# One layer of attention, delta-rule recurrence and routed experts: group norm on four rows, products moved between chunks and tiles, another row order in a weight matrix

## The chip, the cores and the metric

The kernel runs on one core of a Trainium2 chip. Five engines work side by side, each with its own instruction stream: TensorE (PE, with its weight loads shown as PEld), VectorE (DVE), ScalarE (ACT), GpSimd (POOL) and SyncE (SP, which issues most transfers). They wait for each other by semaphores. The metric is the device time of one launch in microseconds; the time given for a kernel is the median of its runs, and one execution more is profiled. All arithmetic is in 32-bit floats; one product of the program stands in the trace as two passes.

## What is computed

A block for 512 tokens of width 1024: a modulated norm, one input projection, two mixing branches (attention with low-rank keys, and a delta-rule recurrence per head), gates, an output projection, and a mixture of 32 experts of which each token takes two. Cut to what the change touches:

```python
def _rwkv7_branch(...):
    ...
    _, y = lax.scan(_rwkv7_step, state0, xs)
    mean = jnp.mean(y, axis=-1, keepdims=True)              # 8 heads of 64
    var = jnp.mean(jnp.square(y - mean), axis=-1, keepdims=True)
    y = ((y - mean) * lax.rsqrt(var + GN_EPS)).reshape(b, s, RWKV_WIDTH) * lnx_w + lnx_b
    bonus = jnp.sum(r_h * k_h * r_k, axis=-1, keepdims=True) * v_h
    out = (y + bonus.reshape(b, s, RWKV_WIDTH)) * g
def _hybrid_layer(...):
    mod = jax.nn.silu(c) @ w_ada + b_ada                    # six rows of 1024
    shift1, scale1, gate1, shift2, scale2, gate2 = jnp.split(mod[:, None, :], 6, axis=-1)
    ...
    gate_a, gate_b = jnp.split(jax.nn.sigmoid(gate_logits), 2, axis=-1)
    y = (gate_a * o_mla + gate_b * o_rwkv) @ w_out
    x = x + gate1 * _rmsnorm(y, g_post_mix)
    h = _modulate(x, g_pre_ffn, shift2, scale2)
    y = _hier_moe(h, ...)        # act = silu(hf @ w_gate[e]) * (hf @ w_up[e]);  act @ w_down[e]
    return x + gate2 * _rmsnorm(y, g_post_ffn)
```

## The kernel before

Activations lie with features on the 128 partitions and the 512 tokens along the free dimension, so a matrix of width 512 is four blocks j of 128 x 512. All buffers are pieces of one tile called arena, all accumulators are the eight banks of ps. Every accumulation is a job with a name; a table (job_list, line 103) gives each job its bank in the order in which the jobs come round a ring of banks, and a product may start only when the job that had the bank before it has been read out. The order of work on each engine is the order in which its stream is written; nothing is reordered.

The stages, in order: modulation and input norm, projections, attention, preparation of the recurrence, the recurrence, group norm and output gates, the output projection over four token tiles, routing, the experts, the final sum.

The recurrence (line 895) runs over four chunks c of 128 tokens. In each, four sub-blocks b are solved one after the other: right_side (lines 831, 835 and 842), solve (line 853), with score blocks (line 793) and transposes (line 800) between them. Into chunks 0, 1 and 2 eight products of a gate block of the next projection (gate_steps, line 725: one 128 x 128 by 128 x 512 product at a time) are woven, two to a sub-block; chunk 3 has none. chunk_output (lines 868 to 873) closes a chunk; chunks 0 to 2 also make the next state.

Behind the last chunk TensorE's stream is: the four mean products gm (a 128 x 128 matrix that averages over the 64 rows of a head), the gate block gb1_0, the four variance products gv with the same matrix, the gate blocks gb1_1 to gb1_3, then a wait for rwkv_out, the eight output products or0 to or7 (four passes of k each), a wait for mix = 8, and the output projection yo: four token tiles i, two halves n, eight k each. VectorE subtracts the means, adds epsilon to each 128 x 512 variance block, takes four reciprocals of 128 x 512 (line 1667) behind ScalarE's four square roots (line 1238), and for each block multiplies, scales, adds the bonus and multiplies by the gate; rwkv_out is raised once, after the last block. For each or job it makes one block of MIX (lines 1687 and 1689, semaphore mix).

The second half of the modulation (chunks ada8 to ada11 of w_ada) is made on VectorE by a generator, late_step: eight steps for each chunk (line 1354, then seven times line 1357) over a weight block MODW of 2 MB. There is one MODW buffer. SP loads the next chunk into it (line 415) when the chunk before is summed (ada_ready). The first step of a chunk waits for its load. The steps are called from VectorE's stream at fixed places: two behind each of or0 to or3, four behind or6 and or7, eight behind the residual of tile 0 and eight behind that of tile 1. TensorE then sums each chunk over the partitions: ada8 and ada9 (line 621) behind tile 0, ada10 and ada11 (lines 611 and 613) behind tile 2. The residual of tile i is made by lines 1697 to 1707 once tile i is projected.

When tile 3 is projected (yo3_1), SP starts on the weights of the experts: gate and up (line 422, 1 MB each) and down (line 425, 1 MB), into six buffers each. The experts run in 16 pairs; pair m takes the buffers of pair m - 3, so from pair 3 on a load waits for the products of an earlier pair. A down matrix of 256 x 1024 lies on the partitions with row k * 128 + p on partition p, in two runs of 4 KB; a gate or up matrix of 1024 x 256 has rows 8p to 8p + 7 on partition p, one run of 8 KB. VectorE multiplies the two halves of the experts' hidden rows in gated (line 1839), TensorE transposes the result in two blocks of 128 columns (line 1005).

## Time and profile before

| | us |
|---|---|
| median of 3 runs | 999.01 |
| lowest and highest | 997.28 and 1010.24 |
| the profiled execution | 1001.56 |
| its span, first to last instruction | 999.8 |
| PE busy in the span | 837.4 |
| VectorE, ScalarE, GpSimd busy | 406.8, 236.0, 80.9 |

The profiled execution is 2.55 us above the median. A window of the profile gives, for a stretch of the span, each engine's busy time with its number of instructions, the mean clock that TensorE was granted (1.00 is 2.4 GHz, 0.50 is 1.2 GHz), the busy share of the 16 DMA engines, and what they moved. The chain is the work that ended last, followed backwards; "issue" in it is time in which an engine waited for nothing that the profile shows. Busy time alone does not tell what bounds the kernel: the stages have different limits.

### The profile page before, as it was taken

The page shows a single profiled execution, that of the slowest core. Times are in us where ns is not written, and L with a number is a line of the kernel's source. Part 1 is how long each engine was busy: PE and PEld are TensorE (multiplying, and loading weights), DVE is VectorE, ACT ScalarE, POOL GpSimd, SP SyncE. Part 2 cuts the span into 40 slices and gives each one's busy share as a digit, 9 for nine tenths or more (in the row PEclk, how much of TensorE's full clock was granted, in tenths as well). Part 3 has the DMA queues.
Part 4 walks back from the last instruction along what each step waited for, and adds up shares of the span by engine and source line. Part 5 has one row for each costly group of instructions (what it writes and reads, how often), then busy time and mean ns, then how long its engine had stood idle before and what let it go on. Part 6 is the DMA issues. An engine that isn't in the chain of part 4 may idle for free.

```text
span 999.8 us, 9612 instructions
## 1 busy us (share of the span) xinstructions
PE 837.4 (84%) x3579; PEld 415.0 (42%) x3580; DVE 406.8 (41%) x745; ACT 236.0 (24%) x501; POOL 80.9 (8%) x71
## 2 busy tenths in 40 slices
PE   3899999999998999999999789961399787878750
PEld 2443444444443544676764335431144232323210
DVE  1515682564639967322227654546011010101016
ACT  3211024332337300222122002120143131313102
POOL 0000720000004000000000000002211010100000
PEclk9999999999999999999869999975599998989885
DMA  9920626040220242100222442089389999999715
GB/s 349 327 85 6 100 92 244 0 148 0 85 85 0 85 127 62 65 1 1 86 90 79 168 159 93 1 340 411 113 329 415 417 416 417 416 418 417 321 58 220
DMA packets 80628, 181.21 MB, mean 181 GB/s; under 512 B 32973, under 2 KB 36165, under 8 KB 71877
## 3 DMA queue, kind: packets, MB, share of 16 engines
q1 hardware_dynamic: 75508, 172.10, 45.8%
q0 software_dynamic: 4864, 8.42, 2.3%
q8 instruction: 29, 0.48, 0.2%
q14 instruction: 19, 0.15, 0.0%
q10 hardware_dynamic: 208, 0.06, 0.0%
HBM read 175.25 MB, written 13.70 MB: 189 GB/s over the span
## 4 chain that ended last, share of the span: by engine, by line
PE 70%; DMA 10%; SPq 7%; DVE 6%; issue 3%; ACT 2%; POOL 1%; ACTq 1%; POOLq 0%; DVEq 0%
PE ps L598 26%; PE ps L725 11%; DMA arena<-in_w_exp_up 7%; PE ps L714 6%; PE ps L997 6%; SPq L422 5%; PE ps L1016 3%; SPq L425 2%; PE ps L853 2%; PE ps L793 2%; PE ps L764 2%; PE ps L842 1%; PE ps L647 1%; PE ps L835 1%; PE ps L990 1%
## 5 line engine op out<-in xcount | busy, mean ns | idle before, releaser
L598 PE MATMUL ps<-arena 128*128 128x512 f32 (+6 forms) x642 | 276.3, 590 | 15.3 <-issue 5.2
L598 PEld LDWEIGHTS ps<-arena 128*128 128x128 f32 (+3 forms) x642 | 116.3, 190 | 161.5 <-issue 154.8
L997 PE MATMUL ps<-arena 128*64 128x512 f32 x512 | 133.3, 668 | 38.8 <-DMA arena<-in_w_exp_up 36.6
L725 PE MATMUL ps<-arena 128*128 128x512 f32 x256 | 117.5, 602 | 0.0
L997 PEld LDWEIGHTS ps<-arena 128*64 128x64 f32 x512 | 49.5, 153 | 117.7 <-issue 115.1
L1281 ACT ACTIVATE arena<-ps,arena 128x128 f32<-128x128 f32 x128 | 46.3, 467 | 138.9 <-PE ps L990 138.9
L714 PE MATMUL ps<-arena 128*128 128x512 f32 x160 | 73.9, 592 | 0.0
L725 PEld LDWEIGHTS ps<-arena 128*128 128x128 f32 x256 | 46.4, 190 | 50.2 <-issue 48.1
L1016 PE MATMUL ps<-arena 128*64 128x512 f32 x256 | 59.2, 601 | 1.4 <-DVE arena L1841 1.4
L1839 DVE TENSOR_TENSOR arena<-ps,arena 128x256 f32<-128x256 f32 x16 | 6.8, 425 | 104.8 <-ACT arena L1274 104.8
L1841 DVE COPY arena<-ps 128x256 f32<-128x256 f32 x16 | 6.8, 424 | 99.4 <-PE ps L1005 99.4
L1357 DVE SCALAR_TENSOR_TENSOR arena<-arena 128x512 f32<-128x512 f32 x56 | 42.1, 752 | 2.0
L1625 DVE COPY arena<-ps 32x256 f32<-32x256 f32 x32 | 13.5, 420 | 70.9 <-PE ps L835 30.6
L714 PEld LDWEIGHTS ps<-arena 128*128 128x128 f32 x160 | 29.6, 189 | 29.5 <-issue 26.9
L990 PE MATMUL ps<-arena 128*128 128x128 f32 x128 | 17.5, 283 | 27.3 <-DMA arena<-normed_tokens,arena 27.3
L1016 PEld LDWEIGHTS ps<-arena 128*64 128x64 f32 x256 | 19.7, 136 | 29.7 <-issue 29.7
L1135 ACT ACTIVATE arena<-ps,arena 128x128 f32<-128x128 f32 (+3 forms) x32 | 16.9, 527 | 64.1 <-DVE arena L1510 64.0
L532 POOL IOTA arena<- 128x8 int32 x1 | 0.1, 141 | 346.6 <-PE ps L958 346.6
L1210 ACT COPY arena<-ps 32x256 f32<-32x256 f32 x32 | 11.6, 363 | 67.4 <-PE ps L853 33.8
L1845 DVE TENSOR_SCALAR arena<-ps,arena 128x512 f32<-128x512 f32 x16 | 12.0, 751 | 37.3 <-PE ps L1016 37.3
L548 POOL DMA_INDIRECT arena<-normed_tokens,arena x16 | 16.2, 1011 | 133.2 <-PE ps L990 129.3
L990 PEld LDWEIGHTS ps<-arena 128*128 128x128 f32 x128 | 15.1, 146 | 28.2 <-issue 28.2
(313 smaller groups left out, 904.6 us busy)
## 6 DMA issues: line engine op xcount, KB each, us to landing
arena<-in_w_exp_gate SPq DMA_DIRECT2D x32, 1024.0 KB, 19.9
arena<-in_w_exp_up SPq DMA_DIRECT2D x32, 1024.0 KB, 23.4
arena<-in_w_exp_down SPq DMA_DIRECT2D x32, 1024.0 KB, 24.8
arena<-in_w_ada SPq DMA_DIRECT2D x12, 2048.0 KB, 7.9
arena<-in_w_in SPq DMA_DIRECT2D x7, 2048.0 KB, 8.0
arena<-in_x SPq DMA_DIRECT2D x2, 2048.0 KB, 10.9
arena<-in_w_out SPq DMA_DIRECT2D x2, 2048.0 KB, 10.2
arena<-expert_rows SPq DMA_DIRECT2D x4, 1024.0 KB, 8.0
```

Of the source, the lines that this page charges most:

```text
L422: sp.dma_start(WG[s][:, n], I[w][0, bass.ds(e, 1)].rearrange("a (p k) n -> p (a k) n", p=P)).then_inc(sem(landed_sem), 16)
L425: sp.dma_start(WD[s], I["w_exp_down"][0, bass.ds(e, 1)].rearrange("a (k p) n -> p (a k) n", p=P)).then_inc(sem(landed_sem), 16)
L598: mm = T.matmul(o, lhs(k), rhs(k), start=(k == 0), stop=(k == n_k - 1))
L714: mm = T.matmul(b, w[:, k, t * P:(t + 1) * P], h(k), start=(k == 0), stop=(k == ND - 1))
L725: mm = T.matmul(b, w[:, k, t * P:(t + 1) * P], h(k), start=(k == 0), stop=(k == ND - 1))
L764: mm = T.matmul(b[r, kb * P:], V[:, kb, hd * VD:(hd + 1) * VD], PT[:, hd % 2, kb, kb * P:], start=(kb == 0), stop=(kb == NT - 1))
L793: mm = T.matmul(banks[g][:, j * P:(j + 1) * P], src[r, j, c * CH:(c + 1) * CH], AR[r, j, c, a, :], start=True, stop=True)
L990: mm = T.transpose(ps[:, X_BANKS[n], k * P:(k + 1) * P], XG[:, s, (4 * n + k) * P:(4 * n + k + 1) * P], IDENT)
L997: mm = T.matmul(ps[HALF[h], GU_BANK[p], :], HG[:, p, k, HALF[h]], WG[s + h][:, :, k, :], start=(k == 0), stop=(k == ND - 1))
L1016: mm = T.matmul(ps[HALF[h], DN_BANK[n], :], ACTT[:, p, k, HALF[h]], WD[s + h][:, k, n * 512:(n + 1) * 512], start=(k == 0), stop=(k == 1))
L1281: ins = A(HG[:, s, k, :], ps[:, X_BANKS[n], (k % 4) * P:(k % 4 + 1) * P], ACT.Identity, bias=MODB2[:, k:k + 1], scale=MODA2[:, k:k + 1])
L1357: ins = v.scalar_tensor_tensor(a, w[:, k, :], SILC[:, k:k + 1], a, ALU.mult, ALU.add)
```

## The change

Five edits.

1. Gate block gb1_0 moves from behind the means into chunk 3, with its bank (7) from that ring: eight products, two to a sub-block, as in the chunks before.
2. The group norm's variance is made compact. A 128 x 32 matrix IND puts the variances of block j's two heads on rows 32j and 32j + 1 of one bank (job gv), so epsilon, square root and reciprocal run once on 128 x 512 instead of four times. Four products with a 32 x 128 matrix SELC (jobs gr0 to gr3) spread the result to the blocks. VectorE multiplies by that bank, then one instruction does scale and add; GpSimd has added lnx_b to the bonus beforehand. Two more constants are built by eight small VectorE instructions at the start. The gate blocks gb1_1 to gb1_3 lie around gv and gr in pieces of 4, 8 and 12 products.
3. rwkv_out is counted per block, and or0 waits for it per k; yo0_0 waits for mix per k.
4. The steps of ada9 move from behind or6 and or7 to behind the residual of tile 0, so 16 steps stand there; ada8 and ada9 on TensorE move from behind tile 0 to behind tile 1.
5. A down matrix is loaded with rows 2p and 2p + 1 on partition p, one run of 8 KB; gated writes its product in the matching order.

```diff
@@ job_list, last_jobs
-            jobs.append((f"gb0_{c + 1}", RING_G))
+        jobs.append((f"gb0_{c + 1}" if c < NC - 1 else "gb1_0", RING_G))
...
-    jobs = [f"gm{j}" for j in range(NJ)] + ["gb1_0"] + [f"gv{j}" for j in range(NJ)] + ["gb1_1", "gb1_2", "gb1_3"]
+    jobs = [f"gm{j}" for j in range(NJ)] + ["gb1_1", "gv", "gb1_2"] + [f"gr{j}" for j in range(NJ)] + ["gb1_3"]
...
-        jobs += {0: ["ada8", "ada9"], 2: ["ada10", "ada11"]}.get(i, [])
+        jobs += {1: ["ada8", "ada9"], 2: ["ada10", "ada11"]}.get(i, [])
@@ SyncE, load_down
-                sp.dma_start(WD[s], I["w_exp_down"][0, bass.ds(e, 1)].rearrange("a (k p) n -> p (a k) n", p=P)).then_inc(sem(landed_sem), 16)
+                sp.dma_start(WD[s], I["w_exp_down"][0, bass.ds(e, 1)].rearrange("a (p k) n -> p (a k) n", p=P)).then_inc(sem(landed_sem), 16)
@@ GpSimd
+            for j in range(NJ):
+                drained(pool, f"bon{j}")
+                nc.gpsimd.tensor_scalar(BONUS[:, j, :], BONUS[:, j, :], par("lnx_b", j), None, ALU.add).then_inc(sem("bonus"), 1)
...
@@ TensorE
-                gates = gate_steps(f"gb0_{c + 1}", WGB[0], c + 1) if c < NC - 1 else iter(())
+                gates = gate_steps(f"gb0_{c + 1}", WGB[0], c + 1) if c < NC - 1 else gate_steps("gb1_0", WGB[1], 0)
...
-            pe.wait_ge(sem("gb1_landed"), 16)
-            gate_block("gb1_0", WGB[1], 0)
+            gates = itertools.chain(*(gate_steps(f"gb1_{t}", WGB[1], t) for t in range(1, 4)))
+            for _ in range(4):
+                next(gates)
+            b = fill("gv")
             for j in range(NJ):
                 pe.wait_ge(sem("y_sq"), j + 1)
-                project(f"gv{j}", lambda k: BOM, lambda k: T1[:, j, :], 1)
-            for t in range(1, 4):
-                gate_block(f"gb1_{t}", WGB[1], t)
+                mm = T.matmul(b[SUB * j:SUB * j + SUB, :], IND, T1[:, j, :], start=True, stop=True)
+            mm.then_inc(psum_full[bank_of("gv")], 1)
+            for _ in range(8):
+                next(gates)
+            pe.wait_ge(sem("y_rstd"), 1)
+            for j in range(NJ):
+                r = slice(SUB * j, SUB * j + SUB)
+                project(f"gr{j}", lambda k: SELC[r, :], lambda k: GNR[r, :], 1)
+            for _ in gates:
+                pass
...
-                if i == 0:
+                if i == 1:
                     ada(8)
                     ada(9)
@@ ScalarE
+            take_gate("gb1_0", GB[1][:, 0, :])
             for j in range(NJ):
                 act.wait_ge(sem("y_c"), j + 1)
...
+            act.wait_ge(sem("y_var"), 1)
+            A(GNR, GNR, ACT.Sqrt).then_inc(sem("y_sqrt"), 1)
@@ VectorE
+            v.reciprocal(GNR, GNR).then_inc(sem("y_rstd"), 1)
+            dve.wait_ge(sem("y_rstd"), 1)
+            for j in range(NJ):
+                full(dve, f"gr{j}")
+                v.tensor_tensor(YT[:, j, :], YT[:, j, :], bank(f"gr{j}"), ALU.mult).then_inc(psum_free[bank_of(f"gr{j}")], 1)
...
+                link(v.scalar_tensor_tensor(YT[:, j, :], YT[:, j, :], par("lnx_w", j), BONUS[:, j, :], ALU.mult, ALU.add))
+                v.tensor_tensor(YT[:, j, :], YT[:, j, :], G[:, j, :], ALU.mult).then_inc(sem("rwkv_out"), 1)
...
-                for _ in range((2, 2, 2, 2, 0, 0, 4, 4)[j]):
+                for _ in range((2, 2, 2, 2, 0, 0, 0, 0)[j]):
                     next(late_step)
...
-                    for _ in range(ND):
+                    for _ in range(ND + 8 * (i == 0)):
                         next(late_step)
@@ VectorE, gated
-                v.tensor_tensor(ACTB[:, p, :], ps[:, GU_BANK[p], FF:], SIL[:, p, :], ALU.mult).then_inc(sem("act_ready"), 1)
+                v.tensor_tensor(ACTB[:, p, :].rearrange("t (k q) -> t q k", k=2), ps[:, GU_BANK[p], FF:].rearrange("t (q k) -> t q k", k=2),
+                                SIL[:, p, :].rearrange("t (q k) -> t q k", k=2), ALU.mult).then_inc(sem("act_ready"), 1)
```

TensorE, sub-blocks 0 to 3 of chunk 3, before (line 793 scores, 853 solve, 842 right_side, 800 transposes):

```order
L793 MATMUL ps<-arena 128x128 x8
L853 MATMUL ps<-arena 32x64 x8
L793 MATMUL ps<-arena 128x128 x8
L842 MATMUL ps<-arena 32x64 x8
L853 MATMUL ps<-arena 32x64 x8
L800 MATMUL ps<-arena 128x128 x4
L842 MATMUL ps<-arena 32x64 x8
```

The same place now (line 732 is the gate product, 800 scores, 860 solve, 849 right_side, 807 transposes):

```order
L732 MATMUL ps<-arena 128x512
L800 MATMUL ps<-arena 128x128 x8
L860 MATMUL ps<-arena 32x64 x8
L732 MATMUL ps<-arena 128x512
L800 MATMUL ps<-arena 128x128 x8
L849 MATMUL ps<-arena 32x64 x8
L732 MATMUL ps<-arena 128x512
L860 MATMUL ps<-arena 32x64 x8
L732 MATMUL ps<-arena 128x512
L807 MATMUL ps<-arena 128x128 x4
L849 MATMUL ps<-arena 32x64 x8
```

One gate product stands behind each right_side and each solve.

TensorE behind the last chunk, before (line 598 is project: gm, gv, or and yo; 725 gate blocks; 621, 611 and 613 modulation sums):

```order
L598 MATMUL ps<-arena 128x512 x4
L725 MATMUL ps<-arena 128x512 x8
L598 MATMUL ps<-arena 128x512 x4
L725 MATMUL ps<-arena 128x512 x24
L598 MATMUL ps<-arena 128x512 x48
L621 MATMUL ps<-arena 64x1 x16
L598 MATMUL ps<-arena 128x512 x32
L611 MATMUL ps<-arena 128x512
```

And now (605 gm and gr, 732 gate blocks, 940 gv, 956 or, 966 yo, 628, 618 and 620 modulation sums):

```order
L605 MATMUL ps<-arena 128x512 x4
L732 MATMUL ps<-arena 128x512 x4
L940 MATMUL ps<-arena 32x512 x4
L732 MATMUL ps<-arena 128x512 x8
L605 MATMUL ps<-arena 128x512 x4
L732 MATMUL ps<-arena 128x512 x12
L956 MATMUL ps<-arena 128x512 x32
L966 MATMUL ps<-arena 128x512 x32
L628 MATMUL ps<-arena 64x1 x16
L966 MATMUL ps<-arena 128x512 x16
L618 MATMUL ps<-arena 128x512
```

The gate block is gone from behind gm, gv is four products of 32 rows, gr is new, and 32 yo products (two tiles) now stand ahead of the sums of line 628.

VectorE at the residual of tile 0, with what each instruction waits for, before (lines 1705 and 1707 make the residual, 1354 and 1357 are the steps of a modulation chunk, 1697 begins tile 1):

```order
L1705 SCALAR_TENSOR_TENSOR arena<-ps,arena 128x512 [waits dve_step]
L1707 TENSOR_TENSOR arena<-arena 128x512 [waits psum_free4]
L1354 TENSOR_SCALAR arena<-arena 128x512 [waits psum_full5,modw_landed,x1]
L1357 SCALAR_TENSOR_TENSOR arena<-arena 128x512 [waits dve_step] x7
L1697 TENSOR_TENSOR arena<-arena 128x1 [waits y_ss,ada_ready]
```

The same place now (1736 and 1738, 1387 and 1390, 1728):

```order
L1736 SCALAR_TENSOR_TENSOR arena<-ps,arena 128x512 [waits dve_step]
L1738 TENSOR_TENSOR arena<-arena 128x512 [waits psum_free4]
L1387 TENSOR_SCALAR arena<-arena 128x512 [waits psum_full6,modw_landed,x1]
L1390 SCALAR_TENSOR_TENSOR arena<-arena 128x512 [waits dve_step] x7
L1387 TENSOR_SCALAR arena<-arena 128x512 [waits psum_full7,modw_landed,ada_ready]
L1390 SCALAR_TENSOR_TENSOR arena<-arena 128x512 [waits dve_step] x7
L1728 TENSOR_TENSOR arena<-arena 128x1 [waits y_ss,ada_ready]
```

Two chunks of steps stand where one stood, and the second waits for a load that is issued only when the first is done.

## Rows read from the trace of the kernel before

**Rows 1.** Windows: stretch, length, busy us (instructions) per engine, PEclk, DMA share, GB/s

```profile
486.48:518.82 32.34, 30.31 (x234) 25.00 (x233) 6.13 (x12) 6.39 (x14) 0.00 (x0) 0.58 0.05 15
490.00:492.00 2.00, 2.00 (x15) 1.88 (x15) 0.41 (x1) 0.00 (x0) 0.00 (x0) 0.51 0.00 0
553.45:558.66 5.21, 0.00 (x0) 0.03 (x1) 4.97 (x5) 0.60 (x1) 0.00 (x0) 0.96 0.77 262
558.66:590.56 31.90, 29.21 (x64) 12.73 (x65) 19.79 (x29) 0.00 (x0) 0.00 (x0) 0.95 0.43 154
750.00:925.00 175.00, 144.91 (x646) 60.70 (x644) 17.60 (x33) 43.62 (x110) 21.69 (x22) 0.92 1.02 417
```

**Rows 2.** Timeline of PE in chunks 2 and 3: start us, us, engine, line, operation

```profile
456.78 1.10 PE L831 MATMUL ps<-arena 64*128 64x64 f32 x8
475.20 1.16 PE L793 MATMUL ps<-arena 64*128 64x128 f32 x16
480.42 0.34 PE L889 MATMUL ps<-arena 128*64 128x64 f32 x4
482.67 0.43 PE L868 MATMUL ps<-arena 64*64 64x128 f32 x4 [0.52 <-issue]
486.48 1.10 PE L831 MATMUL ps<-arena 64*128 64x64 f32 x8
```

**Rows 3.** The chain of work that ended last, 517 to 653: start us, us, what

```profile
517.05 0.43 PE ps L873 x3
518.85 3.67 PE ps L598 x8
532.82 20.60 PE ps L725 x48
553.42 5.24 issue
590.56 13.97 PE ps L598 x32
604.53 3.48 PE ps L621 x32
608.01 27.66 PE ps L598 x64
639.17 13.75 PE ps L598 x32
```

**Rows 4.** Timeline of ScalarE and VectorE between the last chunk and or0

```profile
529.48 0.60 ACT L1164 ACTIVATE arena<-ps 128x512 f32<-128x512 f32 x1 [5.10 <-PE ps L725]
531.31 1.28 ACT L1238 ACT_TABLE_LOAD   x1 [1.23 <-DVE arena L1663]
532.61 2.61 ACT L1238 ACTIVATE arena<-arena 128x512 f32<-128x512 f32 x4
552.45 3.35 DVE L1667 RECIPROCAL arena<-arena 128x512 f32<-128x512 f32 x1
```

**Rows 5.** Chain and timeline of the start: products of 32 columns, and the first product

```profile
27.06 1.90 PE ps L639 x16
...
10.54 0.46 PE L628 MATMUL ps<-arena 120*128 120x120 f32 x1 [10.54 <-DMA arena<-rope_inv_freq]
```

**Rows 6.** VectorE at tile 0's residual, and the landing times of line 415's four loads

```profile
610.19 0.69 DVE L1707 TENSOR_TENSOR arena<-arena 128x512 f32<-128x512 f32 x1
610.92 0.49 DVE L1354 TENSOR_SCALAR arena<-arena 128x512 f32<-128x512 f32 x1
611.45 5.48 DVE L1357 SCALAR_TENSOR_TENSOR arena<-arena 128x512 f32<-128x512 f32 x7
...
DMA to landing us min/median/max: 7.6/7.8/7.9
```

**Rows 7.** Windows over the first expert loads, in issue order gate, up, down (columns as Rows 1)

```profile
658.50:661.00 2.50, 0.00 (x0) 0.00 (x0) 2.00 (x5) 1.28 (x3) 0.00 (x0) 0.50 0.99 406
661.00:666.00 5.00, 4.61 (x22) 4.61 (x23) 1.81 (x4) 0.47 (x3) 0.00 (x0) 0.50 1.04 434
668.50:673.50 5.00, 5.00 (x13) 1.35 (x12) 3.00 (x17) 1.55 (x2) 0.00 (x0) 1.00 1.03 425
673.50:676.00 2.50, 2.32 (x6) 0.26 (x4) 0.08 (x1) 0.00 (x0) 0.12 (x1) 1.00 0.98 397
```

More of the change, by code:

```diff
@@ L8 @@
+import itertools
 import math
@@ L227, in layer @@
         MIX = at(80, ND, S)
+        GNR, SELC, IND = at(179, S), at(186, P), at(186.5, SUB)
         XN2, YS, JUNK = at(128, NT, D), at(128, NT, D), at(104, D)
@@ L932, in _ @@
+            for _ in gates:
+                pass
             pe.wait_ge(sem("or_landed"), 16)
-            pe.wait_ge(sem("rwkv_out"), 1)
             for j in range(ND):
-                project(f"or{j}", lambda k: WOR[:, k, j * P:(j + 1) * P], lambda k: YT[:, k, :], NJ)
+                b = fill(f"or{j}")
+                for k in range(NJ):
+                    if j == 0:
+                        pe.wait_ge(sem("rwkv_out"), k + 1)
+                    mm = T.matmul(b, WOR[:, k, j * P:(j + 1) * P], YT[:, k, :], start=(k == 0), stop=(k == NJ - 1))
+                mm.then_inc(psum_full[bank_of(f"or{j}")], 1)
@@ L936, in _ @@
             for n in range(2):
                 pe.wait_ge(sem(f"wo{n}_landed"), 16)
-            pe.wait_ge(sem("mix"), 8)
             for i in range(NT):
                 for n in range(2):
-                    project(f"yo{i}_{n}", lambda k: MIX[:, k, i * P:(i + 1) * P], lambda k: WO[n][:, k, :], ND)
-                if i == 0:
+                    b = fill(f"yo{i}_{n}")
+                    for k in range(ND):
+                        if i == 0 and n == 0:
+                            pe.wait_ge(sem("mix"), k + 1)
+                        mm = T.matmul(b, MIX[:, k, i * P:(i + 1) * P], WO[n][:, k, :], start=(k == 0), stop=(k == ND - 1))
@@ L943, in _ @@
+                    mm.then_inc(psum_full[bank_of(f"yo{i}_{n}")], 1)
+                if i == 1:
                     ada(8)
@@ L1234, in _ @@
                 act.wait_ge(sem("y_sq"), j + 1)
-            take_gate("gb1_0", GB[1][:, 0, :])
-            for j in range(NJ):
-                act.wait_ge(sem("y_var"), j + 1)
-                A(KK[:, j, :], KK[:, j, :], ACT.Sqrt).then_inc(sem("y_sqrt"), 1)
-                act.wait_ge(sem("y_sqrt"), j + 1)
+            act.wait_ge(sem("y_var"), 1)
+            A(GNR, GNR, ACT.Sqrt).then_inc(sem("y_sqrt"), 1)
+            act.wait_ge(sem("y_sqrt"), 1)
             for t in range(1, 4):
```

37 lines of the change are left out of this document (20 added, 17 removed).

## The prediction, written before the changed kernel ran

> **What bounds the kernel now.** I read the windows by stage first, then the chain of waits for the stages that the change touches, then timelines at the places where the chain leaves TensorE. Up to the end of the output projection TensorE sets the time: the chain from 518 to 653 us is one run of products with two holes [rows 3]. The reader should see four losses there. In chunk 3 TensorE is busy nearly all the time but its clock is 0.58 on average, and the fall comes at 490 [rows 1]: chunk 3 is the only chunk without gate products. At 553.42 TensorE stands 5.24 us, because VectorE is still at the last of four reciprocals of 3.35 us each [rows 3, 4]. Behind that hole the clock was low for a while: 64 passes took 29.21 us, where 64 passes of the same shape take 27.66 later [rows 1, 3]. And between the end of that stretch and 590.56 lie 2.7 us, in which VectorE sums a modulation chunk before it finishes mix [rows 1, 3]. The experts are another stage. From 750 to 925 the DMA engines are full (share 1.02, 417 GB/s) and TensorE is not (144.91 of 175 us) [rows 1]: there bytes and their rate decide, and work on VectorE (17.60 us of 175) is free.
>
> **The change part by part.** Stretches are measured from the trace of the one profiled execution, 1001.56 us, 2.55 above the median.
>
> *Chunk 3.* In chunk 2 the stretch from the first right side to the first product behind the last gate product is 456.78 to 480.42, 23.64 us, with eight gate products in it and the clock full [rows 2]. Chunk 3 now has the same stream less one score block (1.16 us with its overlap, 1.1 from start to start). Starting at 486.48 it would be done at 509.0; the output part took 3.8 us in chunk 2 (482.67 to 486.48) [rows 2], so 512.8. From the last output product to the first mean product were 518.85 - 517.48 = 1.4 us [rows 3]. Now gm0 also waits until ScalarE has taken gb1_0 out of the same bank, a sigmoid of 0.60 us [rows 4] that stands behind the two copies of the chunk: 0.7 with the handover. gm then starts at 514.9 and not at 518.85: **-3.9**. The bounds: at half clock a pass takes 0.86, not 0.43, so eight products of two passes cost 13.7 and nothing is gained back: +14.4, a rival below.
>
> *From the first mean product to the first output-projection product*, before 518.85 to 590.56, 71.7 us [rows 3]. Now TensorE has 8 passes of gm, 48 of gates and 64 of or: 120 at 0.43 (20.60 / 48, 27.66 / 64) [rows 3], 51.7 us, and gv and gr with 8 passes each. For gv the nearest row is the products with 32 output columns at the start, 16 passes in 1.90 us [rows 5]: four ran side by side, so gv takes 1.0; one after the other it would be 3.4. gr has 32 rows of weights and 128 columns; no row has that form; I take half of 3.4, 1.7 (bounds 0.9 and 3.4). Sum 54.4: **-17.3** (bounds -18.1 and -13.2). This counts no wait, so each needs its cover. gv wants the squares, which follow the four means at 0.9 us intervals and are done before the four gate products ahead of gv end, 6.9 us after gm began. gr wants the reciprocal: from the end of gv (7.9) one add of 0.7, a table load of 1.28, a root of 0.65, a reciprocal of 3.35 [rows 4] and some 0.5 of handovers, so 14.4; the eight gate products end at 14.8. That is a margin of 0.4 us only, and a longer chain would show as a wait of that size. or0 wants the blocks: VectorE needs 0.69 + 0.78 + 0.69 and handovers, 2.25 a block [rows 6], from 15.7 to 24.8; TensorE is there at 26.9. So the 5.24 us hole, the slow clock behind it (1.6) and the 2.7 us before yo0 are gone; the last since no modulation steps stand behind or6 and or7 and the per-k wait needs mix 8 only 6 us into yo0_0.
>
> *The output projection*, before 590.56 to 652.92, 62.4 us without a wait [rows 3]. This is where the change pays. Let yo0 start at 0. VectorE ends the residual of tile 0 at 610.88 - 590.56 = 20.3, as before [rows 3, 6], and only then sums ada9: 610.92 to 616.93, 6.0 us [rows 6], so 26.4. MODW is one buffer, so the load of ada10 starts then, and the four such loads landed 7.6 to 7.9 us after issue [rows 6]: 34.2. ada10 is summed at 40.2, the load of ada11 lands at 48.0 (the residual of tile 1, 4 us, is hidden in this wait), and ada11 is ready at 54.0. TensorE has 13.97 + 13.83 + 3.48 + 13.83 + 1.75 = 46.9 us of work up to the sum of ada11: tile 0, tile 1, ada8 and ada9, tile 2, and half of the 3.5 us between 635.67 and 639.17 [rows 3]. It then waits 7.2 us with tile 3 queued behind it; SP's expert loads wait for tile 3. Before, ada9 was summed already behind or7, one load earlier. After a hole of 5.24 us the clock cost 1.6 us [rows 1, 3]; I add the same. **+8.8** (bounds: 0, if the chain of two loads were hidden after all, and 11, with the longest landing and twice the clock's loss). What is late next is only the start of the expert stage.
>
> *Down matrices in 8 KB runs.* At 2.5 us a load the first expert loads can be told apart by their order: windows with gate and up matrices, 8 KB runs, show 434 and 425 GB/s, windows with down matrices, 4 KB runs, 406 and 397 [rows 7]. 1.05 MB at 401.5 takes 2.61 us, at 429.5 2.44. Of 32 down loads six are issued ahead of routing and two land behind the last up matrix, so 24 shorten the full stretch: 24 x 0.17, **-4.1** (bounds 0, and -5.6 by the two outer windows). The Trainium skill, "DMA: Bandwidth & Descriptors", section Specifications, puts line rate at runs of 512 B and more; by that rule 4 KB and 8 KB runs move alike and this edit gives 0. The trace differs by 7%, though from windows of 2.5 us whose ends need not be a load's; the rule is kept as a rival.
>
> *Edits at nothing.* Eight small VectorE instructions at the start (at most 0.3 us each, 2 us in all) are covered by the wait of TensorE's first product for a DMA until 10.54 [rows 5]; without that cover, 2 us. The four adds on GpSimd are wanted some 60 us or more after their products: they lie ahead of the chunk loop, and chunk 2 begins at 456.78 [rows 2]; uncovered, 5 us. gated's new write order can cost twice an instruction of 0.4 us in a pair; VectorE is busy a tenth of that stretch [rows 1].
>
> Sum: -3.9 - 17.3 + 8.8 - 4.1 = -16.5. The profiled execution becomes 985.1, the median 999.0 - 16.5 = **982.5**.
>
> **The rivals.**
>
> *The modulation loads are hidden.* If ada10's load and sum were ready when TensorE comes, the 8.8 fall away: 973.7. For it speaks that before the change TensorE never waited for these sums. Against it, the two loads and three sums between 20.3 and 54.0 follow each other by one buffer, and a load's landing hardly varies.
>
> *Chunk 3 stays at half clock.* This is the way to a slower kernel. The clock fell at 490.0 [rows 1], when TensorE had been for 3.5 us at the right side of chunk 3, products of 64 columns [rows 2]; the first gate product would come only after that right side, at 490.5, so in this execution the fall precedes the cure. Two gate products to a sub-block may then be too little to bring the clock back, where sparse work left it low up to 517. Then gm starts at 518.85 + 13.7 + 0.7 = 533.2, 18.3 later than forecast: 1000.8, slower than before. It decides from 16.5 us of loss on, which is nine tenths of the chunk at half clock; a clock that returns after one gate product costs 1 to 3 us. Against it: chunks 1 and 2 began with the same right side, and their stretches ran at full clock [rows 2]. So I expect the fall at one start in three or four, and a lasting one in fewer.
>
> *The down matrices move as before.* If the full stretch is limited by bytes alone and the 4 KB windows were slow for the small transfers that share them, the runs' length changes nothing and 4.1 us stay: 986.6. For it speaks that the DMA share is above 0.97 in all four windows; against it, that both kinds of window show their own rate twice [rows 7].
>
> **How the numbers follow.** Forecast 0.53 (its own range 978 to 988, from the bounds of gv, gr, the load chain and the rate). Down matrices unchanged 0.15 (986.6). Modulation loads hidden 0.10 (973.7). Chunk 3 at half clock throughout 0.12 (1000.8), for part of it 0.06 (about 992). Something not seen, 0.04. The range from 973 to 996 leaves out the whole half-clock chunk and the unseen, 0.16 together. A change under 2% (below 979 or above 1019) is about what a measurement of this kernel cannot tell from none. Faster by over 2%: the hidden loads and the low end of the forecast, 0.25. Slower by over 2%: 0.03. The rest is 0.72.
>
> **What would show it.** Chunk 3: a window over it with clock near 1.00 and gm starting near 515; a clock of 0.5 there decides for the rival. Norm: no "issue" piece between gate blocks and or, a wait ahead of gr under 0.5 us. Projection: one TensorE hole of about 7 us before the second line 618 product, ended by VectorE's line 1390, and two holes on VectorE of about 8 us each ended by a load of w_ada; no such hole would make the prediction wrong by most of 9 us towards faster. Experts: more than 417 GB/s in the full stretch, about 425, and a stretch shorter by 4 us.

## The result and the profile after

| | before | after |
|---|---|---|
| median of the runs taken together, us | 1003.76 | 994.68 |
| lowest and highest | 997.20 and 1010.63 | 991.33 and 1003.57 |
| the profiled execution | 1001.56 | 994.51 |
| its span | 999.8 | 992.8 |

The ratio is 0.9919, with a 95% interval from 0.9894 to 0.9944: some 8.1 us less by the ratio and 9.1 between the medians, where 16.5 were forecast. (The runs of before taken beside those of after have a median 4.75 us above the 999.01 of the forecast, so gains are compared, not times.) Between the two profiled executions the gain is 7.0 us of span, and the steps account for it (the sum leaves out the first row, which is contained in the second):

| stretch, us | before | forecast | after |
|---|---|---|---|
| right side of chunk 3 to the first mean product | 32.4 | 28.4 | 38.0 |
| start of the first mean product | 518.85 | 514.9 (-3.9) | 523.51 (+4.7) |
| means to the first line of the projection | 71.7 | 54.4 (-17.3) | 54.2 (-17.5) |
| output projection | 62.4 | 71.2 (+8.8) | 71.6 (+9.3) |
| everything behind it | 346.9 | 342.8 (-4.1) | 343.5 (-3.4) |
| sum | | -16.5 | -7.0 |

Windows of the kernel after (stretch, its length, busy time of PE, PEld, DVE, ACT and POOL with instructions, then clock, DMA share, GB/s), which answer to [rows 1]: the four stages, and of the first the piece ahead of the fall and the piece at the low clock.

```profile
485.50:523.51 38.01, 35.96 (x251) 24.07 (x249) 6.13 (x12) 6.98 (x15) 0.00 (x0) 0.73 0.05 16
523.51:577.71 54.20, 54.20 (x137) 23.34 (x138) 31.53 (x45) 7.51 (x10) 0.00 (x0) 1.00 0.52 191
577.71:649.34 71.63, 65.57 (x182) 32.07 (x181) 32.31 (x57) 10.37 (x29) 0.00 (x0) 0.93 0.16 59
750.00:925.00 175.00, 140.32 (x639) 58.59 (x634) 20.18 (x34) 44.01 (x111) 21.26 (x21) 0.92 1.02 420
485.50:488.65 3.15, 3.15 (x27) 2.95 (x25) 0.00 (x0) 1.52 (x3) 0.00 (x0) 1.00 0.32 130
488.65:508.80 20.15, 20.15 (x103) 13.21 (x103) 4.42 (x8) 1.09 (x3) 0.00 (x0) 0.50 0.00 0
```

The clock fell in the right side again, 3.15 us after its start, with TensorE busy all the time, and it came back only 20 us later, with the gate products that now stand in the chunk. TensorE's timeline shows the fall within one group of eight products (the last right-side line takes 1.92 where the same line took 1.10), and the first gate product behind it:

```profile
485.50 1.10 PE L838 MATMUL ps<-arena 64*128 64x64 f32 x8
486.53 1.10 PE L842 MATMUL ps<-arena 128*128 128x64 f32 x8
487.56 1.10 PE L838 MATMUL ps<-arena 64*128 64x64 f32 x8
488.60 1.92 PE L842 MATMUL ps<-arena 128*128 128x64 f32 x8
490.31 2.02 PE L732 MATMUL ps<-arena 128*128 128x512 f32 x2
```

The chain of the kernel after, from the last low gate product through the norm and the projection (start, length, engine and line), answers to [rows 3]:

```profile
505.88 2.01 PE ps L732 x2
509.96 1.05 PE ps L732 x2
...
523.51 3.67 PE ps L605 x8
527.18 3.43 PE ps L732 x8
530.61 1.00 PE ps L940 x8
531.61 7.06 PE ps L732 x16
538.67 1.07 PE ps L605 x8
539.74 10.50 PE ps L732 x24
550.24 27.47 PE ps L956 x64
577.71 13.75 PE ps L966 x32
...
603.85 7.81 DMA arena<-in_w_ada
617.77 7.85 DMA arena<-in_w_ada
631.85 2.05 PE ps L618 x2
```

From 523.51 to 591 there is no "issue" piece left: each product begins as the one before ends. The wide reciprocal ended at 538.43 and the first spreading product began at 538.67, as the gate products ahead of it ended: a margin of 0.24 us where the forecast had 0.4. In the projection the chain leaves TensorE for VectorE's sums and two loads of w_ada. VectorE's timeline shows it waiting for them, for the second one less, since the residual of tile 1 lies in that wait, and the hole itself stands in TensorE's timeline:

```profile
611.75 0.49 DVE L1387 TENSOR_SCALAR arena<-arena 128x512 f32<-128x512 f32 x1 [7.92 <-DMA arena<-in_w_ada]
...
625.71 0.49 DVE L1387 TENSOR_SCALAR arena<-arena 128x512 f32<-128x512 f32 x1 [3.99 <-DMA arena<-in_w_ada]
```

```profile
608.58 15.46 PE L966 MATMUL ps<-arena 128*128 128x512 f32 x32
...
631.85 2.05 PE L618 MATMUL ps<-arena 128*128 128x512 f32 x2 [6.06 <-DVE arena L1390]
```

Line 618 takes 2.05 us there and took 1.02 ahead of the hole: the clock had fallen in the wait. It had also been low for a while at the start of the first of these lines, tile 2 behind the tiny sums of line 628: 15.46 us, where 32 passes of that form take 13.75 in the chain above.

### The profile page after: what moved, and what is told of

It is laid out like the page before. It is cut to its first block, busy times and chain, and to the rows that moved or that the text cites. A ratio compares the mean times of both kernels' runs of the same rounds, so it can differ in the third digit from the quotient of the medians.

```text
span 992.8 us, 9624 instructions
## 1 busy us (share of the span) xinstructions
PE 830.2 (84%) x3587; PEld 407.8 (41%) x3588; DVE 396.9 (40%) x740; ACT 234.1 (24%) x498; POOL 87.2 (9%) x75
## 4 chain that ended last, share of the span: by engine, by line
PE 68%; DMA 16%; DVE 7%; ACT 3%; issue 2%; SPq 2%; POOL 1%; ACTq 1%; POOLq 0%; DVEq 0%
PE ps L605 18%; PE ps L732 12%; DMA arena<-in_w_exp_up 12%; PE ps L1023 6%; PE ps L721 6%; PE ps L1042 3%; PE ps L966 3%; PE ps L956 3%; SPq L424 2%; DVE arena L1390 2%; PE ps L800 2%; PE ps L771 2%; PE ps L860 2%; DMA arena<-in_w_ada 2%; PE ps L849 1%
## 5 line engine op out<-in xcount | busy, mean ns | idle before, releaser
L605 PE MATMUL ps<-arena 128*128 128x512 f32 (+4 forms) x450 | 188.7, 581 | 8.1 <-DVE arena L1459 2.9
L1023 PE MATMUL ps<-arena 128*64 128x512 f32 x512 | 129.1, 650 | 38.9 <-DMA arena<-in_w_exp_up 36.7
L732 PE MATMUL ps<-arena 128*128 128x512 f32 x256 | 123.8, 621 | 0.0
L605 PEld LDWEIGHTS ps<-arena 128*128 128x128 f32 (+4 forms) x450 | 78.1, 187 | 106.3 <-issue 100.6
L721 PE MATMUL ps<-arena 128*128 128x512 f32 x160 | 73.9, 592 | 0.0
L732 PEld LDWEIGHTS ps<-arena 128*128 128x128 f32 x256 | 46.4, 193 | 47.9 <-issue 45.4
L1042 PE MATMUL ps<-arena 128*64 128x512 f32 x256 | 59.2, 601 | 1.4 <-DVE arena L1873 1.4
L966 PE MATMUL ps<-arena 128*128 128x512 f32 x128 | 57.0, 606 | 0.0
L1870 DVE TENSOR_TENSOR arena<-ps,arena 128x256 f32<-128x256 f32 x16 | 9.7, 605 | 106.0 <-ACT arena L1299 106.0
L721 PEld LDWEIGHTS ps<-arena 128*128 128x128 f32 x160 | 29.6, 189 | 29.5 <-issue 26.9
L1016 PE MATMUL ps<-arena 128*128 128x128 f32 x128 | 17.5, 282 | 27.6 <-DMA arena<-normed_tokens,arena 27.6
L966 PEld LDWEIGHTS ps<-arena 128*128 128x128 f32 x128 | 24.9, 196 | 30.5 <-issue 30.5
L956 PE MATMUL ps<-arena 128*128 128x512 f32 x64 | 27.6, 592 | 0.0
```

The costliest lines, as they stand in the source:

```text
L605: mm = T.matmul(o, lhs(k), rhs(k), start=(k == 0), stop=(k == n_k - 1))
L721: mm = T.matmul(b, w[:, k, t * P:(t + 1) * P], h(k), start=(k == 0), stop=(k == ND - 1))
L732: mm = T.matmul(b, w[:, k, t * P:(t + 1) * P], h(k), start=(k == 0), stop=(k == ND - 1))
L956: mm = T.matmul(b, WOR[:, k, j * P:(j + 1) * P], YT[:, k, :], start=(k == 0), stop=(k == NJ - 1))
L966: mm = T.matmul(b, MIX[:, k, i * P:(i + 1) * P], WO[n][:, k, :], start=(k == 0), stop=(k == ND - 1))
L1023: mm = T.matmul(ps[HALF[h], GU_BANK[p], :], HG[:, p, k, HALF[h]], WG[s + h][:, :, k, :], start=(k == 0), stop=(k == ND - 1))
```

## The experiments

Each kernel is the changed kernel with one edit, timed beside runs of the kernel before; ratios are to that kernel, and the changed kernel's own is 0.9919. The gain of one edit is the difference of ratios times some 1002 us; a ratio is not the quotient of two medians and can differ from it by some tenths of a per cent. One execution of each kernel was profiled, so a stretch read from a trace is that of one execution.

**Is the fill worth what was forecast?** Edit 1 alone taken back.

```diff
-        jobs.append((f"gb0_{c + 1}" if c < NC - 1 else "gb1_0", RING_G))
+        if c < NC - 1:
+            jobs.append((f"gb0_{c + 1}", RING_G))
-                gates = gate_steps(f"gb0_{c + 1}", WGB[0], c + 1) if c < NC - 1 else gate_steps("gb1_0", WGB[1], 0)
+                gates = gate_steps(f"gb0_{c + 1}", WGB[0], c + 1) if c < NC - 1 else iter(())
...
+            pe.wait_ge(sem("gb1_landed"), 16)
+            gate_block("gb1_0", WGB[1], 0)
             gates = itertools.chain(*(gate_steps(f"gb1_{t}", WGB[1], t) for t in range(1, 4)))
```

> The changed kernel with edit 1 alone taken back: gate block gb1_0 stands behind the means again, chunk 3 has no gate products. By the forecast, filling the chunk was worth 3.9 us in the chunk and 6.9 us of gate products behind it, so this kernel should be 10.8 us slower than the changed one, about 1005. By the theory that chunk 3 runs at the low clock with and without gate products, it is worth what the two traces give: from the right side of chunk 3 to the first mean product 38.0 us with the eight products, 32.4 us without them and 6.9 us for them behind the means, so this kernel should be only 1.3 us slower, about 996, and show the low clock from about 489 to the end of chunk 3.

998.61 us, ratio 0.9949 (0.9927 to 0.9972), so by the ratios 3.0 us slower than the changed kernel, with intervals that overlap, and far from 10.8. Its window over chunk 3 and its chain behind the means:

```profile
486.90:519.26 32.36, 30.30 (x235) 25.17 (x233) 6.12 (x12) 6.40 (x14) 0.00 (x0) 0.58 0.05 17
```

```profile
519.26 3.67 PE ps L606 x8
522.93 10.30 PE ps L733 x24
```

The chunk is that of before (32.4 us at a clock of 0.58 [rows 1, 2]), and 10.30 us of gate products follow the means where the changed kernel has 3.43: 39.2 us in all against 38.0. In these two executions the fill was worth 1.2 us. The 3.0 of the ratios is more; a table further down shows how that can be.

**Does a transfer bring the fall?** The load of w_o_rwkv ended shortly before the clock fell in both kernels, so it was a suspect. It was moved behind chunk 3.

```diff
-            full(sp, "gb0_3")
-            sp.dma_start(WOR, wsrc(W["w_o_rwkv"], 0, D)).then_inc(sem("or_landed"), 16)
             full(sp, f"y{NC - 1}_1")
             load_modulation(8)
+            full(sp, "gb0_3")
+            sp.dma_start(WOR, wsrc(W["w_o_rwkv"], 0, D)).then_inc(sem("or_landed"), 16)
```

> The changed kernel with one transfer moved: the load of w_o_rwkv, which runs at 400 GB/s through the end of chunk 2 and the start of chunk 3 and ends shortly before the clock falls, starts only behind the first modulation load, after chunk 3. Theory of the products (a stretch of small products between the last gate product of chunk 2 and the first of chunk 3 lets the clock fall): the fall stays, the stretch from the right side of chunk 3 to the first mean product stays near 38 us, the time within 1 us of the changed kernel. Rival, the transfer brings the fall: the granted clock stays at 1.00 through chunk 3, the stretch takes 28.4 us, the time falls by 9.6 us to about 985.

994.29 us, ratio 0.9907 (0.9874 to 0.9940): no change. The fall came at 488.6 as in the changed kernel, the stretch took 37.99 us. The transfer is not the cause.

**Does a gate product in the right side hold the clock?** First two products moved, then one.

```diff
@@ both kernels
+                    between = c == NC - 1 and b == 0
                     for g in range(2):
                         right_side(c, g, b)
-                    next(gates, None)
+                        if between and g == 0:
+                            next(gates)
+                    if not between:
+                        next(gates, None)
@@ the kernel with two early also
+                if c == NC - 2:
+                    pe.wait_ge(sem("gb1_landed"), 16)
+                    last = gate_steps("gb1_0", WGB[1], 0)
+                    next(last)
                 chunk_output(c)
```

> The changed kernel with two of the eight gate products of chunk 3 moved: one ahead of the output products of chunk 2, one between the two halves of the right side of chunk 3. Theory of the products: the 10 us without a gate product ahead of 490 become three pieces of at most 5 us, the granted clock stays at 1.00 through chunk 3, the stretch from the right side to the first mean product goes from 38.0 to about 28 us, the time falls by 9 us to about 985.5. Rival, the fall has another cause than these products (the transfer, or the state of the chip at that time): the clock falls again near 489, the time stays within 1.5 us of the changed kernel.

> The changed kernel with one gate product moved, from behind the right side of chunk 3 to between its two halves; the eight output products ahead of it stay as they are. In the runs without it the clock fell 3.1 to 3.3 us after the right side began. If that gap without a gate product alone decides, the fall goes, the stretch from the right side to the first mean product takes 28.2 us and the time is 7 us below the changed kernel, about 987.5. If the whole run of small products from the end of chunk 2 on counts, the clock still falls near 489 and the time stays within 1.5 us of the changed kernel.

With two early: 987.53 us, ratio 0.9838 (0.9801 to 0.9875), 8.1 us below the changed kernel. With the one between the halves alone: 987.00, ratio 0.9859 (0.9825 to 0.9893), 6.0 us below. First a window of the kernel with two early, then windows of the kernel with one, over chunk 3 and over an earlier stretch:

```profile
485.48:513.65 28.17, 25.44 (x248) 17.71 (x247) 6.13 (x12) 6.98 (x15) 0.00 (x0) 1.00 0.06 16
```

```profile
489.96:518.44 28.48, 26.43 (x251) 17.99 (x249) 6.13 (x12) 7.00 (x15) 0.00 (x0) 1.00 0.08 22
459.00:470.00 11.00, 11.00 (x67) 7.48 (x66) 2.21 (x4) 0.36 (x1) 0.00 (x0) 0.53 0.01 1
```

At the full clock the stretch is 28.48 us with all eight gate products in it, and 28.17 with the seven that the kernel with two early leaves there: the 28.4 of the forecast. So the forecast's work in the chunk was right and its clock was not. The intervals of both kernels lie below that of the changed one. The second window of the kernel with one shows the same fall elsewhere: in chunk 2, whose right side has no product between its halves in that kernel.

**What brings a low clock back?** All eight gate products in one piece behind the right side of the first sub-block.

```diff
-                    next(gates, None)
+                    for _ in range(8 if c == NC - 1 else 1):
+                        next(gates, None)
```

> The changed kernel with the eight gate products of chunk 3 all in one piece behind the right side of its first sub-block, instead of two to a sub-block. Theory of the density: the clock still falls near 489, in the right side, but returns within the piece (eight products, 14 us at the low clock, less if it returns in it), so the low stretch is under 10 us and not 20; the later sub-blocks, without gate products, may then fall again as in the kernel before. Rival, the low clock lasts some 20 us whatever runs in it: low from 489 to about 509 as in the changed kernel. The time within 4 us of the changed kernel in both; the length of the low stretch tells them apart.

995.59 us, ratio 0.9926 (0.9895 to 0.9957), as the changed kernel. Windows of it, and the piece in TensorE's timeline:

```profile
490.00:494.00 4.00, 4.00 (x12) 2.69 (x13) 0.41 (x1) 0.00 (x0) 0.00 (x0) 0.57 0.00 0
494.00:510.00 16.00, 15.46 (x152) 10.60 (x151) 4.91 (x10) 2.96 (x8) 0.00 (x0) 1.00 0.00 1
510.00:518.00 8.00, 7.32 (x62) 4.76 (x63) 0.80 (x2) 0.75 (x2) 0.00 (x0) 0.57 0.00 0
```

```profile
491.42 8.17 PE L732 MATMUL ps<-arena 128*128 128x512 f32 x16
```

The clock fell all the same and was back within the piece (8.17 us for products that take 6.9 at full clock); it fell again in the last sub-block and the output, which now had no gate product. That the dense piece brought it back is not shown by this. In the kernel with the sums behind tile 0 (below), which has two gate products to a sub-block like the changed one, the clock was back as soon:

```profile
489.00:493.50 4.50, 4.50 (x27) 2.88 (x27) 0.41 (x1) 0.00 (x0) 0.00 (x0) 0.62 0.00 0
```

A mean of 0.62 over 4.5 us is 3.4 us at half clock, where the changed kernel had 20. So a low stretch has no fixed length, and what ends it stays open.

The chunk-3 stretches of all profiled executions, from windows like those above:

| kernel | product between the halves | us | mean clock |
|---|---|---|---|
| before; fill taken back (neither with gate products) | no | 32.4; 32.4 | 0.58; 0.58 |
| changed; transfer late; 4 KB runs (below) | no | 38.0; 38.0; 38.0 | 0.73 |
| ada9 first; sums behind tile 0; old norm (below) | no | 33.3; 30.1; 30.1 | 0.85; 0.94; 0.94 |
| one piece of eight | no | 33.6 | 0.85 |
| one between; two early; all gaps (below; three products of gb1_1 more) | yes | 28.5; 28.2; 28.7 | 1.00 |
| both cures (below) | yes | 29.7 | 0.94, low only in the output |

Without a product between the halves the clock fell in nine executions of nine; with one, in four executions, it never fell in the right side. The time at which chunk 3 begins does not tell them apart: 485.2 to 490.1 in the nine, 485.5 to 490.0 in the four. With two gate products to a sub-block and none between the halves, the low stretch that begins in the right side lasted some 3.4, 10 or 20 us. In the three executions in which it was shorter than 20 us, the clock fell once more behind TensorE's wait for ScalarE, and the products behind it lost some 1.7 us: the means took 5.37 us for 3.67, as in the chain with the sums behind tile 0:

```profile
515.83 5.37 PE ps L605 x8
```

So the fill is worth between 39.2 - 38.0 = 1 and 39.2 - 30.1 - 1.7 = 7 us from one profiled execution to another; the 3.0 of the ratios lies between.

**Can the modulation stall be taken away?** The steps of ada9 first went ahead of the residual of tile 0, then TensorE's sums of ada8 and ada9 back behind tile 0 as well.

```diff
-                for _ in range((2, 2, 2, 2, 0, 0, 0, 0)[j]):
+                for _ in range((2, 2, 2, 2, 0, 0, 0, 8)[j]):
...
-                    for _ in range(ND + 8 * (i == 0)):
+                    for _ in range(ND):
@@ the second kernel also
-                if i == 1:
+                if i == 0:
                     ada(8)
                     ada(9)
```

> The changed kernel with edit 4 set otherwise: the eight steps of ada9 on VectorE stand behind the last block of mix, ahead of the residual of tile 0, instead of behind that residual, so the loads of ada10 and ada11 start about 14 us earlier; TensorE's sums stay behind tiles 1 and 2. Theory of the chain of loads: TensorE's wait of 7 to 8 us ahead of ada11 and the slow clock behind it go, the output projection takes 62.8 us instead of 71.6, the time falls by 8.8 us to about 986. Rival: the wait is only moved (VectorE is late with the residual of tile 0, or the load of ada11 lands late as before), the projection stays over 68 us and the time within 3 us of the changed kernel.

> The changed kernel with the steps of ada9 behind the last block of mix, as in the run with ada9 first, and TensorE's sums of ada8 and ada9 behind tile 0 as before the change. In that run the steps of ada10 had waited 9.5 us on VectorE for TensorE's sums behind tile 1, since the accumulator of ada8 has to be read first. Theory of the chain: with the sums early, ada10 is summed right behind the residual of tile 0, ada11 is ready before TensorE comes, the projection takes 62.8 us (65.3 with the sums late, 71.6 in the changed kernel) and the time is 8.8 us below the changed kernel, about 985.7. Rival: the load of ada11 is what is late, and the projection stays at 65 us, the time at 988.

The first: 986.88 us, ratio 0.9814 (0.9772 to 0.9855), with a projection of 65.3 us, 6.3 less than 71.6 and not 8.8. In the profiled execution chunk 3 also came out 4.8 us shorter than the changed kernel's (38.01 - 33.26, from the table), of which the means lost 1.7 again; so the time fits the expectation and the projection does not. VectorE's and TensorE's timelines say what was late:

```profile
605.54 0.49 DVE L1387 TENSOR_SCALAR arena<-arena 128x512 f32<-128x512 f32 x1 [9.53 <-PE ps L628]
```

```profile
625.46 1.10 PE L618 MATMUL ps<-arena 128*128 128x512 f32 x2 [1.46 <-DVE arena L1390]
```

The load of ada10 was early now, but its steps write the accumulator that TensorE had still to read for ada8, behind tile 1: they waited 9.5 us for it. The second kernel: 983.02 us, ratio 0.9850 (0.9802 to 0.9897). The intervals of the two overlap, so the times do not tell them apart (the ratio is even higher, the median lower); the chain through the projection does:

```profile
571.73 13.73 PE ps L966 x32
585.46 3.48 PE ps L628 x32
588.94 29.11 PE ps L966 x64
618.05 0.86 PE ps L618 x2
```

No wait is left, and the projection takes 63.6 us, 8.1 less than in the changed kernel. The 0.8 missing against 62.8 lies in the 29.11 for 64 passes, which took 27.66 before [rows 3]: behind the tiny sums of line 628 the clock was low for 3.4 us.

**What is the compact norm worth?** Edit 2 taken back: four variance products, four roots and four reciprocals, and rwkv_out raised once.

```diff
-                mm = T.matmul(b[SUB * j:SUB * j + SUB, :], IND, T1[:, j, :], start=True, stop=True)
+                project(f"gv{j}", lambda k: BOM, lambda k: T1[:, j, :], 1)
...
-            v.reciprocal(GNR, GNR).then_inc(sem("y_rstd"), 1)
+                link(v.reciprocal(KK[:, j, :], KK[:, j, :]))
```

> The changed kernel with the compact norm taken back: four variance blocks, four square roots and four reciprocals, one raise of rwkv_out behind the last block; the chunk stays filled, so the gate products of gb1_0 no longer stand in this stretch. By the forecast's account the stretch from the first mean product to the first output-projection product was bound by the chain of reciprocals on VectorE (71.7 us, with a hole of 5.24 us on TensorE), so with eight gate products less it stays near 71.7 us, the hole grows by 6.9 to about 12 us, and the kernel is 17.3 us slower than the changed one, about 1012, slower than before the change too. Rival: the stretch was bound by TensorE's products, it shrinks by 6.9 us to 65, and the kernel is about 10 us slower, 1005.

1002.00 us, ratio 1.0019 (0.9991 to 1.0047): all of the change's gain is gone, 10.0 us by the ratios. The chain of this kernel behind chunk 3:

```profile
517.17 8.80 PE ps L600 x16
525.97 20.60 PE ps L727 x48
546.57 5.59 issue
552.16 29.42 PE ps L600 x64
```

The stretch takes 64.4 us: the hole is 5.6 us for the old 5.2 and the slow clock behind it stays, but eight gate products less stand ahead. The rival of this run was right in the size and not in its reason: TensorE still waits for VectorE, so its products alone do not bound the stretch. The expectation that the hole grows overlooked that gb1_0 had stood ahead of the variance products; with it gone, those products and the reciprocals start earlier too. Of the 64.4 us some 1.7 are the low clock in the first products (8.80 us for 16 passes that took 3.67 + 3.43 before), which the changed kernel did not have.

**What are the 8 KB runs worth?** Edit 5 alone taken back.

```diff
-                sp.dma_start(WD[s], I["w_exp_down"][0, bass.ds(e, 1)].rearrange("a (p k) n -> p (a k) n", p=P)).then_inc(sem(landed_sem), 16)
+                sp.dma_start(WD[s], I["w_exp_down"][0, bass.ds(e, 1)].rearrange("a (k p) n -> p (a k) n", p=P)).then_inc(sem(landed_sem), 16)
```

> The changed kernel with edit 5 alone taken back: down matrices in two runs of 4 KB on a partition, gated in its old order. By the forecast, from windows of 2.5 us at 401 and 430 GB/s, the 8 KB runs were worth 24 x 0.17 = 4.1 us: this kernel 4.1 us slower than the changed one, the full stretch near 417 GB/s and not 421. By the rival, in which a run's length changes nothing, the time stays within 0.5 us of the changed kernel and the rate at 421.

996.87 us, ratio 0.9944 (0.9911 to 0.9978), by the ratios 2.5 us slower, with intervals that overlap. The trace is sharper. The timeline of one line sums up its instructions; of gated, one to a pair of experts, it gives the first and last start, in the kernel before, in this one and in the changed one:

```profile
L1839 DVE TENSOR_TENSOR arena<-ps,arena x16: 424/425/425, 729.6 to 960.1; 128x256 f32<-128x256 f32 x16
```

```profile
L1870 DVE TENSOR_TENSOR arena<-ps,arena x16: 424/425/425, 731.9 to 958.9; 128x256 f32<-128x256 f32 x16
```

```profile
L1870 DVE TENSOR_TENSOR arena<-ps,arena x16: 600/602/616, 727.3 to 952.9; 128x256 f32<-128x256 f32 x16
```

With 8 KB runs the pairs take 225.6 us (225.3 to 225.6 in all eleven profiles that have them), with 4 KB runs 227.0: the edit is worth 1.5 us. The kernel before had 230.5 with the same 4 KB runs, and the chains of its last pair and of this kernel's say why:

```profile
944.81 6.62 PE ps L997 x16
```

```profile
946.60 3.65 PE ps L1023 x16
```

In the profiled execution of before the clock was at half in the last pair, where no load is left to hide it: 3.0 us.

**Both losses taken away, and then every chunk start.** The first kernel joins the two early products, the steps of ada9 ahead of the residual and the sums behind tile 0. The second gives each chunk start the same two early products and puts three gate products of gb1_1 ahead of the means, where TensorE waited for ScalarE.

```diff
@@ the second kernel
+            gates = itertools.chain(*(gate_steps(f"gb1_{t}", WGB[1], t) for t in range(1, 4)))
+            for _ in range(3):
+                next(gates)
             for g in range(2):
                 drained(pe, f"y{NC - 1}_{g}")
```

> The changed kernel with both losses taken away together: two gate products of chunk 3 stand early (one ahead of the output products of chunk 2, one between the halves of the right side), the steps of ada9 stand behind the last block of mix, and TensorE sums ada8 and ada9 behind tile 0. If the two losses are separate, the gains add: 7.0 us for the early products as measured, 8.8 us for the projection at 62.8 us: 994.5 - 15.8 = 978.7, below every other kernel here. Rival: the clock falls elsewhere instead (in the norm or the projection), and only the larger of the two is kept: about 986.

> The version with both losses taken away (977.8 us), with the cure of chunk 3 given to every chunk start: a gate product ahead of each chunk's output products and one between the halves of each right side; and three of the gate products of gb1_1 stand ahead of the first mean product, where TensorE waited 2.2 to 2.9 us for ScalarE, two and not four behind the means. If gaps without a gate product are what lets the clock fall, it stays at 1.00 from chunk 1 to the norm (in the version before it fell at 510 to 515 and 517 to 522, and in two other runs at 459 in chunk 2), the four means take 3.67 and not 5.37 us, and about 2.2 us of idle time go too: 3 to 5 us below 977.8, about 974. Rival: the reciprocal is late for the spreading products, since less work stands ahead of them, and TensorE waits there instead: no gain.

The first: 977.78 us, ratio 0.9768 (0.9734 to 0.9802), where 978.7 was expected from the sum; by the ratios the gain over the changed kernel is 15.1 us for 15.8, so the two losses are separate. The second: 975.44 us, ratio 0.9736 (0.9705 to 0.9767), and a window over chunks 1 to 3, the norm and the first part of the projection:

```profile
420.00:583.00 163.00, 160.96 (x1132) 95.33 (x1130) 63.46 (x105) 31.91 (x63) 0.00 (x0) 1.00 0.26 91
```

The clock is full over all of it. The means took 3.43 us instead of the 5.37 of the first kernel, whose clock had fallen in the chunk's output and again behind TensorE's wait for ScalarE. The gain over the first kernel by the medians is 2.3 us, less than the 3 to 5 expected, and the intervals overlap.

## Why the prediction was wrong, step by step

**Chunk 3, -3.9: wrong, and this is the miss.** The term assumed the full clock. The prediction had the mechanism, in its rival of chunk 3 at half clock: the fall comes in the right side, and the first gate product stands behind it. But it expected such a fall at one start in three or four, because chunks 1 and 2 begin alike and had held in the one execution it read, although the same execution showed the fall at chunk 3 itself; there it came in all nine profiled executions without a product between the halves. The measured term is +4.7, 8.6 us off; with the clock held by one or two moved products the same stretch took 28.2 to 28.5 us for a forecast of 28.4. The rival's price for a chunk at half clock throughout, 18.3 us over the forecast, was not reached, since the clock came back after 20 us: 38.0 - 28.4 = 9.6 us. That is the case of half clock for part of the chunk, which had a chance of 0.06 at about 992.

**Norm, -17.3: right**, 54.2 us for 54.4. gv took the 1.00 of the forecast; gr took 1.07 where 1.7 was put between bounds of 0.9 and 3.4: products on 32 rows of weights ran side by side as those with 32 output columns did. The Trainium skill, "TensorE: Matmul & The Clock Gate", Part 3 on packing small matmuls, says that products on different 32-wide tiles of the array run at the same time; eight passes in 1.00 and 1.07 us, against 3.43 for eight full ones, agree. The term holds 6.9 us of gate products that moved into chunk 3; with the old norm put back, the compact norm itself, with the finer waits, is worth 64.4 - 54.2 = 10.2 us, or some 8.5 without the low clock at the start of that stretch.

**Output projection, +8.8: the mechanism right, the sum helped by luck**, +9.3: two loads of w_ada of 7.8 us each stand in the chain, VectorE waits 7.9 and 4.0 us for them and TensorE 6.1. The hole was 6.1 us for 7.2 and the slow clock 3.2 us (65.57 us busy for 62.36) for 1.6, and the two misses cancel: the clock was low behind the sums of line 628 too, so TensorE came later to a wait whose end stood fixed. The kernels without the wait confirm the mechanism. One link of the chain did not show as long as the loads were late, the accumulator of ada8.

**Down matrices, -4.1: the sign right, the size not.** 8 KB runs alone gave 1.5 us, and the full stretch moved 420 GB/s for 417 and not 425. Windows of 2.5 us over single loads had given 7% between the two kinds; over the whole stretch it is under 1%. The rule weighed there, line rate from 512 B up (the Trainium skill, "DMA: Bandwidth & Descriptors", Specifications), was nearer: 0 for 1.5. That the stretch behind the projection still came out at -3.4 was luck: 3.0 us are the half clock in the last pair of before, which has nothing to do with the change, and 1.3 were lost ahead of the pairs (78.0 us from the projection to the first gated instruction, for 76.7).

**Edits at nothing**: gated's new write order costs 0.60 us for 0.42 an instruction, with VectorE busy 20.18 us of 175; the constants and the adds on GpSimd were not tried by themselves, and chunk 3 began at 485.50, not later than 486.48 [rows 2].

## What to carry to other kernels

A clock that held in one execution at a place where TensorE runs only small products is no evidence that it will hold: price the stretch at both levels, and put a dense product inside the run of small ones rather than behind it, since here what stood behind came after the fall. When work is moved to fill a hole on one buffer's chain of loads, follow every use of that buffer and of its accumulator before the place is fixed. A rate read from windows as short as one transfer should be held against the whole stretch before it is multiplied by 24.

## What the runs showed of the hardware that was not expected

TensorE's clock fell without any wait of TensorE that the trace shows just ahead of it: in the changed kernel it was busy 3.15 of the 3.15 us ahead of the fall, with products of 64 columns, and its last wait, of 0.52 us, had ended at 481.68, 7 us earlier. The Trainium skill, "TensorE: Matmul & The Clock Gate", section on HAM oscillation, ties the falls to waits between blocks of products; the projection's 6.06 us hole, with line 618 at 2.05 for 1.02 behind it, agrees with that; in chunk 3 the measurement differs, and it decides: there the clock fell under a run of small products without a wait. Once low, the clock stayed for 3.4 to 20 us, from one profiled execution to another, under a mix in which gate products alternate with small ones; in the changed kernel TensorE was busy 20.15 of 20.15 us of it.

Why the clock fell at the start of chunk 3 in nine of nine executions and at the start of chunk 2, the same instructions, in only two of the twelve that have no product between the halves there is open. Those two (one product between, and 4 KB runs) both fell at 459 and had earlier low stretches at the same times, so something that is settled early in an execution seems to take part; no run separates it.
